# Front loads by need and a Fourier exchange to every sixteenth partition in a hybrid backbone layer

## What was changed

The loads of the first tiles of x wait for the last of the eight w_ada pieces instead of the fifth, and the wait of later ones for the last first-head weights is gone. The first head's weights come in two halves by input rows (512 columns each) instead of in three parts by columns, each half is centred by itself, and the first projection starts its first four products after the first half. The rotary tables (COS, SIN) are issued by GpSimd after the fourth pair of roots, once tile 9 of x is there, and c_M, c_CS and w_f after the whole normalisation. The order tables of head 0 (NORM_FIRST, NORM, EARLY0) are rearranged: squares of a group run ahead, some parts move to later or earlier steps. The exchange writes the 8 partitions r, r+16, ..., r+112 of Xs instead of the 8 neighbouring partitions 8r to 8r+7, and the constant c_M has its rows permuted to fit. All products are the same.

```diff
@@ -48,7 +48,7 @@
     KE = np.zeros((16, 4, 2, 2, 16))
     angE = 2 * np.pi * r * (64 + 128 * q) / 2048.0
     KE[:, 0, 1, 0], KE[:, 0, 1, 1] = np.cos(angE), -np.sin(angE)
-    c["c_M"] = np.concatenate([K.reshape(128, 128), K0.reshape(128, 128), KE.reshape(128, 32)],
+    c["c_M"] = np.concatenate([A.transpose(1, 2, 0, *range(3, A.ndim)).reshape(128, -1) for A in (K, K0, KE)],
                               axis=1).astype(np.float32)
     cc = np.arange(128)
     a128 = 2 * np.pi * ((cc[:, None] * cc[None, :]) % 128) / 128.0
@@ -326,9 +326,7 @@
     for u in range(20):
         g, t = u // 4, u % 4
         if u == 4:
-            q.wait_ge(("wada4",))
-        if u == 8:
-            q.wait_ge(("wing",))
+            q.wait_ge(("wada7",))
         if u >= 12:
             q.wait_ge(("xn0", u - 12))
         src = M.ctx[t // 2, t % 2 * 128:(t % 2 + 1) * 128, :]
@@ -358,8 +356,8 @@
         if r == 0:
             q.wait_ge(("score", b, 3, 3), ("QD", b, 3, 3))
         q.wait_ge(("X", b, r))
-        dma(out=M.Xs[0][8 * r:8 * r + 8, :, :], in_=M.X[r % 6][0:64, :]).then_inc(s.up("shuf%d" % (r % 6), b, r, 0, by=16), 16)
-        dma(out=M.Xs[1][8 * r:8 * r + 8, :, :], in_=M.X[r % 6][64:128, :]).then_inc(s.up("shuf%d" % (r % 6), b, r, by=16), 16)
+        dma(out=M.Xs[0][r::16, :, :], in_=M.X[r % 6][0:64, :]).then_inc(s.up("shuf%d" % (r % 6), b, r, 0, by=16), 16)
+        dma(out=M.Xs[1][r::16, :, :], in_=M.X[r % 6][64:128, :]).then_inc(s.up("shuf%d" % (r % 6), b, r, by=16), 16)
 
     def load_GG(b):
         q.wait_ge(("ggw",), ("state0", b, 3, 0), ("state1", b, 3, 15), ("S0c", b, 3))
@@ -429,14 +427,9 @@
     dma(out=M.ident, in_=M.cd["c_ident"]).then_inc(s.up("ident", by=16), 16)
     for k in range(8):
         dma(out=M.WADA[:, k, :], in_=wada_v[:, k, 0:2048]).then_inc(s.up("wada%d" % k, by=16), 16)
-    dma(out=M.WINR[0][:, :, 256:384], in_=win_v[:, :, 1280:1408]).then_inc(s.up("winv", by=16), 16)
-    dma(out=M.WINR[0][:, :, 0:256], in_=win_v[:, :, 1024:1280]).then_inc(s.up("winqk", by=16), 16)
-    dma(out=M.WINR[0][:, :, 384:512], in_=win_v[:, :, 1408:1536]).then_inc(s.up("wing", by=16), 16)
-    for out, in_ in ((M.COS, M.cd["c_cos"].rearrange("p (t d) -> p t d", t=NT)),
-                     (M.SIN, M.cd["c_sin"].rearrange("p (t d) -> p t d", t=NT)), (M.Mbf, M.cd["c_M"]),
-                     (M.CSbf, M.cd["c_CS"]), (M.wfbf, M.wf_d.rearrange("g c d -> c g d"))):
-        dma(out=out, in_=in_).then_inc(s.up("const", s.total.get("const", 0), by=16), 16)
-
+    for half in range(2):
+        part = slice(4 * half, 4 * half + 4)
+        dma(out=M.WINR[0][:, part, :], in_=win_v[:, part, 1024:1536]).then_inc(s.up("winr0" + "ab"[half], by=16), 16)
 
     e.memset(M.mhalf, -0.5).then_inc(s.up("mhalf"), 1)
     q.wait_ge(("mhalf",))
@@ -473,6 +466,10 @@
                 q.wait_ge(("xn0", 2 * k - 3))
             e.tensor_tensor(out=M.rs[k % 2], in0=M.ve[k % 2], in1=M.mhalf[:, 0:2], op=ALU.pow).then_inc(
                 s.up("rs0", k), 1)
+            if k == 3:
+                q.wait_ge(("xa9", 9))
+                dma(out=M.COS, in_=M.cd["c_cos"].rearrange("p (t d) -> p t d", t=NT)).then_inc(s.up("cos", by=16), 16)
+                dma(out=M.SIN, in_=M.cd["c_sin"].rearrange("p (t d) -> p t d", t=NT)).then_inc(s.up("sin", by=16), 16)
             if k == 7:
                 load_head(0, 1)
 
@@ -481,6 +478,8 @@
                 q.wait_ge(("xn0", 19))
                 dma(out=M.WADG, in_=wada_v[:, :, 2048:3072]).then_inc(s.up("wadg", by=16), 16)
                 load_head(0, 2)
+                for out, in_ in ((M.Mbf, M.cd["c_M"]), (M.CSbf, M.cd["c_CS"]), (M.wfbf, M.wf_d.rearrange("g c d -> c g d"))):
+                    dma(out=out, in_=in_).then_inc(s.up("const", s.total.get("const", 0), by=16), 16)
 
         def RT(h, p):
             part = slice(4 * p, 4 * p + 4)
@@ -614,7 +613,7 @@
 
         def AB():
 
-            q.wait_ge(("const", 64))
+            q.wait_ge(("const", 32))
             for half in range(2):
                 k = RING[0, "AB", half]
                 q.wait_ge(bank.take(k, "AB", 2 * half + 1))
@@ -653,22 +652,21 @@
                     s.up("st1", b, r - 1), 1)
 
         def P(h, t):
-            if (b, h, t) == (0, 0, 0):
-                q.wait_ge(("winqk",))
             if b:
                 q.wait_ge(("hT", t // 4, 5), ("hTa", t // 4, 7), ("cen", 1 if h >= 2 else 0, h))
             else:
-                q.wait_ge(("h0", GROUP_OF_X[t // 4], 1), ("h1", GROUP_OF_X[t // 4], 7), ("cen", 0, h))
+                q.wait_ge(("h0", GROUP_OF_X[t // 4], 1), ("h1", GROUP_OF_X[t // 4], 7))
+                q.wait_ge(("cen", 0, h) if h or t else ("cena",))
             k = MAIN[b, "P", h, t]
             q.wait_ge(bank.take(k, "qkv", b, h, t))
             for ic in range(8):
+                if (b, h, t, ic) == (0, 0, 0, 4):
+                    q.wait_ge(("cen", 0, 0))
                 ins = e.matmul(ps[k][:, 0:384], M.hT[:, ic, t * 128:(t + 1) * 128],
                                W(ic, 1024 + h * 512, 1408 + h * 512), start=ic == 0, stop=ic == 7)
             ins.then_inc(s.up("proj", b, h, t), 1)
 
         def RG(h, tg):
-            if (b, h, tg) == (0, 0, 0):
-                q.wait_ge(("wing",))
             k = MAIN[b, "RG", h, tg]
             q.wait_ge(bank.take(k, "sg", b, h, tg))
             for ic in range(8):
@@ -787,18 +785,19 @@
 HEAD0 = [("P", 0), ("P", 1), ("P", 2), ("P", 3), ("RG", 0), ("P", 4), ("P", 5), ("P", 6), ("P", 7), ("RG", 1),
          ("P", 8), ("P", 9), ("P", 10), ("P", 11), ("RG", 2), ("P", 12), ("P", 13), ("P", 14), ("P", 15), ("RG", 3)]
 NORM_FIRST = [("TAB",), ("SQ", 0), ("SQ", 1), ("RS", 0), ("SCL", 0), ("SCL", 1), ("SQ", 2), ("SQ", 3), ("RS", 1), ("XT", 0),
-              ("XT", 1), ("SCL", 2), ("SCL", 3), ("XT", 2), ("XT", 3), ("ADA",), ("CEN", 0), ("CENB", 0), ("EV", 0), ("SQ", 4), ("SQ", 5), ("RS", 2),
-              ("SCL", 4), ("SCL", 5), ("SQ", 6), ("SQ", 7), ("RS", 3), ("SCL", 6), ("SCL", 7)]
-NORM = {0: [("XT", 4), ("XT", 5)], 1: [("XT", 6), ("XT", 7), ("EV", 1)], 2: [("SQ", 8)], 3: [("SQ", 9), ("RS", 4)], 4: [("SCL", 8), ("SCL", 9)],
-        5: [("SQ", 10), ("XT", 8), ("XT", 9)], 6: [("SQ", 11), ("RS", 5)], 7: [("SCL", 10), ("SCL", 11), ("SQ", 12)],
-        8: [("XT", 10), ("XT", 11), ("EV", 2), ("SQ", 13), ("RS", 6)], 9: [("SCL", 12), ("SCL", 13), ("SQ", 14)],
-        10: [("XT", 12), ("XT", 13), ("SQ", 15), ("RS", 7)], 11: [("SCL", 14), ("SCL", 15), ("SQ", 16)],
-        12: [("XT", 14), ("XT", 15), ("EV", 3), ("SQ", 17), ("RS", 8), ("SCL", 16), ("SCL", 17)],
-        13: [("CP", 0), ("CK", 0), ("CV", 0), ("SQ", 18), ("SQ", 19), ("RS", 9), ("XT", 16), ("XT", 17), ("SCL", 18),
-             ("SCL", 19)], 14: [("S0", 0), ("XT", 18), ("XT", 19), ("EV", 4)]}
-EARLY0 = {5: [("R", 0)], 7: [("X", 0)], 9: [("QD", 0)], 10: [("R", 1)], 12: [("X", 1)], 13: [("QD", 1)],
-          15: [("R", 2), ("KV", 0, 0)], 16: [("ST", 0, 0), ("KV", 0, 1)], 17: [("X", 2), ("ST", 0, 1)],
-          18: [("QD", 2), ("R", 3), ("KV", 0, 2), ("SC", 0)], 19: [("PT", 0), ("X", 3), ("ST", 0, 2), ("SC", 1), ("PT", 1)]}
+              ("XT", 1), ("SCL", 2), ("SCL", 3), ("XT", 2), ("XT", 3), ("ADA",), ("EV", 0), ("CENTRE0",)]
+NORM = {0: [("SQ", 4)], 1: [("SQ", 5), ("RS", 2), ("SCL", 4), ("SCL", 5)], 2: [("SQ", 6)],
+        3: [("SQ", 7), ("RS", 3), ("SCL", 6), ("SCL", 7), ("XT", 4), ("XT", 5), ("XT", 6), ("XT", 7), ("SQ", 8), ("SQ", 9), ("EV", 1),
+            ("RS", 4), ("SCL", 8), ("SCL", 9)],
+        4: [("SQ", 10), ("SQ", 11), ("RS", 5), ("SCL", 10), ("SCL", 11)], 5: [("SQ", 12)], 6: [("SQ", 13), ("RS", 6)],
+        7: [("XT", 8), ("XT", 9), ("SCL", 12), ("SCL", 13)], 8: [("XT", 10), ("XT", 11), ("EV", 2), ("SQ", 14)],
+        9: [("SQ", 15), ("RS", 7), ("SCL", 14), ("SCL", 15)], 10: [("SQ", 16)], 11: [("SQ", 17), ("RS", 8)],
+        12: [("XT", 12), ("XT", 13), ("SCL", 16), ("SCL", 17)],
+        13: [("XT", 14), ("XT", 15), ("EV", 3), ("SQ", 18), ("SQ", 19), ("RS", 9), ("SCL", 18), ("SCL", 19)],
+        14: [("XT", 16), ("XT", 17), ("XT", 18), ("XT", 19), ("EV", 4), ("CP", 0), ("CK", 0), ("CV", 0)], 16: [("S0", 0)]}
+EARLY0 = {6: [("R", 0)], 8: [("X", 0)], 9: [("QD", 0)], 10: [("R", 1)], 12: [("X", 1)], 13: [("QD", 1)], 15: [("R", 2), ("KV", 0, 0)],
+          16: [("KV", 0, 1)], 17: [("X", 2), ("ST", 0, 0)], 18: [("ST", 0, 1), ("QD", 2), ("R", 3), ("KV", 0, 2), ("SC", 0)],
+          19: [("PT", 0), ("X", 3), ("ST", 0, 2), ("SC", 1), ("PT", 1)]}
 
 CONTEXT = {7: [("CP",)], 8: [("CK",)], 9: [("CV",)], 10: [("S0",)]}
 
@@ -1201,11 +1200,20 @@
 
         def CEN(h):
 
-            q.wait_ge(("winr%d" % h, b) if b or h else ("winv",))
-            wv = M.WINR[h][:, :, 256:384]
-            chain(e.tensor_reduce(out=M.wm, in_=wv, op=ALU.add, axis=mybir.AxisListType.X))
+            q.wait_ge(("winr%d" % h, b))
+            chain(e.tensor_reduce(out=M.wm, in_=M.WINR[h][:, :, 256:384], op=ALU.add, axis=mybir.AxisListType.X))
```

(14 more changed lines are left out.)

## The computation

```python
shift, scale, gate = adaln_params(c, w_ada, b_ada)       # silu(c) @ w_ada + b_ada, the same for c_ctx
h_c = modulate(rms_norm(ctx, g_pre), shift_c, scale_c)    # 256 context tokens
h = modulate(rms_norm(x, g_pre), shift, scale)            # 2048 tokens x 1024
f_in, f_gate, q, k, v, r_gate = split(h @ w_in)           # 3072 columns
q = axial_rotary(q, row, col) * QK_SCALE; k = axial_rotary(k, row, col)
ret = bidirectional_retention(q, k, v, decay_logit, st_fwd, st_bwd)   # 4 heads, 16 chunks of 128
mixed = real(fft2(f_in as (16, 2048, 4, 128), axes=(1, 3)))           # Fourier branch, per group of 128
y = concat([(mixed @ w_fourier) * silu(f_gate), group_norm(ret) * gn * silu(r_gate)]) @ w_out
out = x + gate * rms_norm(y, g_post)
```

## Baseline

| what | before |
|---|---|
| time, median of 3 runs | 704.44 us (704.08 to 705.87) |
| the profiled execution: its time, and its span on the slowest core | 706.74 us, 705.2 us |
| shortest and longest core of that execution | core 1: 694.0 us, core 7: 705.2 us |
| TensorE matmuls, busy | 598.0 us (85%) |
| VectorE, ScalarE, GpSimd, busy | 401.8, 362.2, 167.8 us |
| chain that ended last, by engine | PE 66%, DMA 11%, DVE 9%, issue 5%, ACT 5% |
| chain, largest transfers | R<-w_in 6%, R<-R 3% |

### Its profile

How to read it: one execution, slowest core, us unless ns; L and a number is a source line. 1 busy time by engine, 2 the same in 40 slices (tenths; PEclk the granted TensorE clock), 3 DMA queues, 4 the chain that set the end, 5 groups by cost and what they waited for, 6 DMA issues and landing times.

```text
span 705.2 us, 13840 instructions; the slowest of 8 cores (693.9 to 705.2 us)
## 1 busy us (share of the span) xinstructions
PE 598.0 (85%) x4272; PEld 355.4 (50%) x4272; DVE 401.8 (57%) x777; ACT 362.2 (51%) x876; POOL 167.8 (24%) x402
## 2 busy tenths in 40 slices
PE   0307857999979999999999999999999999769994
PEld 0304444665646757544444455665656666333441
DVE  3034657677577673413666546677676854233776
ACT  6034754473544655354677555475665656242332
POOL 6010222433323325200121121342424335000000
PEclk9999998999999999999999999999999999979997
DMA  8999359947063406750599985002000009740983
GB/s 189 178 208 276 125 61 143 216 124 87 1 102 80 122 1 99 150 171 0 145 209 213 158 125 80 1 2 87 35 2 1 2 16 135 103 108 1 294 294 158
DMA packets 32723, 79.38 MB, mean 113 GB/s; under 512 B 5382, under 2 KB 15878, under 8 KB 32524
## 3 DMA queue, kind: packets, MB, share of 16 engines
q0 software_dynamic: 17552, 28.88, 28.0%
q1 hardware_dynamic: 15100, 49.62, 25.9%
HBM read 77.99 MB, written 25.17 MB: 146 GB/s over the span
## 4 chain that ended last, share of the span: by engine, by line
PE 66%; DMA 11%; DVE 9%; issue 5%; ACT 5%; POOL 2%; DVEq 0%; SPq 0%; ACTq 0%; POOLq 0%
PE ps L665 18%; PE ps L743 15%; PE ps L542 7%; PE ps L646 7%; DMA R<-w_in 6%; PE ps L675 6%; ACT R L967 5%; DMA R<-R 3%; DVE R L1156 3%; DVE R L1164 3%; PE ps L695 2%; PE ps L685 2%; PE ps L598 1%; DMA R<-x 1%; DVE R L1161 1%
## 5 line engine op out<-in xcount | busy, mean ns | idle before, releaser
L967 ACT ACTIVATE R<-ps 128x128 bf16<-128x128 f32 (+5 forms) x494 | 247.0, 536 | 289.2 <-PE ps L665 110.8
L665 PE MATMUL ps<-R 128*128 128x384 bf16 x1024 | 189.7, 333 | 18.6 <-DVE R L1161 15.6
L665 PEld LDWEIGHTS ps<-R 128*128 128x128 bf16 x1024 | 98.3, 100 | 80.9 <-issue 26.2
L1156 DVE TENSOR_TENSOR R<-R 128x1024 bf16<-128x1024 bf16 (+4 forms) x186 | 115.5, 657 | 19.0 <-ACT R L967 11.8
L1156 DVE TENSOR_TENSOR R<-ps,R 128x512 bf16<-128x512 f32 (+2 forms) x114 | 72.2, 650 | 93.1 <-PE ps L572 56.2
L743 PE MATMUL ps<-R 128*128 128x512 bf16 x512 | 115.0, 383 | 2.6 <-DVE R L1164 2.2
L1164 DVE SCALAR_TENSOR_TENSOR R<-R,ps 128x128 f32<-128x128 f32 x240 | 82.9, 346 | 56.8 <-PE ps L695 27.7
L499 POOL CAST R<-R 128x128 bf16<-128x128 f32 x240 | 72.6, 306 | 164.6 <-DVE R L1164 164.6
L967 ACT ACTIVATE R<-R 128x512 bf16<-128x512 bf16 (+7 forms) x162 | 95.7, 629 | 13.0 <-DMA R<-x 6.4
L743 PEld LDWEIGHTS ps<-R 128*128 128x128 bf16 x512 | 49.6, 99 | 61.7 <-issue 6.1
L1164 DVE SCALAR_TENSOR_TENSOR R<-ps,R 128x512 bf16<-128x512 bf16 (+1 forms) x64 | 64.9, 1014 | 8.8 <-PE ps L724 5.4
(11 more groups left out here) (74 smaller groups left out, 499.8 us busy)
## 6 DMA issues: line engine op xcount, KB each, us to landing
R<-x SPq DMA_DIRECT2D x48, 512.0 KB, 8.3
out<-R POOLq DMA_DIRECT2D x16, 512.0 KB, 9.2
out<-R SPq DMA_DIRECT2D x16, 512.0 KB, 4.2
R<-w_in POOLq DMA_DIRECT2D x5, 1024.0 KB, 17.0
R<-w_ada POOLq DMA_DIRECT2D x8, 512.0 KB, 23.8
R<-R SPq DMA_DIRECT2D x64, 64.0 KB
R<-w_out POOLq DMA_DIRECT2D x16, 256.0 KB, 7.4
R<-ctx SPq DMA_DIRECT2D x4, 512.0 KB, 12.5
```

The lines of the kernel that those rows point to most:

```text
L665: ins = e.matmul(ps[k][:, 0:384], M.hT[:, ic, t * 128:(t + 1) * 128], W(ic, 1024 + h * 512, 1408 + h * 512), start=ic == 0, stop=ic == 7)
L967: return e.activation(out=out, in_=in_, func=func, **kw)
L1156: return e.tensor_tensor(out=out, in0=in0, in1=in1, op=op)
```

## Expected

TensorE was busy 85% of the span; the change was taken to act on its waits at the front and the Fourier exchange. 704.4 - 6 - 7 = 691.4 us; predicted 691.5, range 684 to 700.

## Measured

The edit saved 1.2% of the run time.

The changed kernel took 697.64 us (median of 4 runs, 697.28 to 698.03) against 704.84 us before (median of 4). The difference of the medians is 7.2 us. The ratio is 0.9880, with a 95% interval of 0.9833 to 0.9927, which is 5.1 to 11.8 us of 704.84. In some executions some cores run at a lower granted clock and the time is up to 8% longer; the times and ratios of the changed kernel and of the experiments leave those out.

A forecast was written before the change was run, and what follows sets the result against it.

The forecast's parts named there:

- 6 us for the front: Start of the kernel, to the last group's projection: earlier first projection and partly covered waits take 6 us off.
- 7 us for the exchange: Second Fourier exchange: 8 of TensorE's 9.06 us wait go on the slowest core, counted as 7 us off the maximum.
- The bound: At the exchange, the maximum can fall no further than to neighbouring cores; the shortest took 694.0 us against 705.2.
- The first projection 6 us earlier, its end 4 to 5: Front of the slowest core: first projection, begun at 53.67 us before, starts 6 us earlier and ends 4 to 5 earlier.
- The sub-estimate for the last w_ada piece: Front loads: with the next x tiles and tables held back, the last w_ada piece comes 3.5 us earlier.
- 2 us of that remain at the second group: Second group of tokens: held-back x arrives later, so perhaps only 2 us of the first projection's lead remain.
- Some 4 us covered before the last group: Later front: squares ahead and the context projection before the last group cover some 4 us of 3.89 and 3.17 us waits.
- The warning of the other side: First rotary: late x and tables stall VectorE some 8 us, exchanges no quicker, about 709 us; chance of slower 0.06.

The follow-up runs named there:

- the front alone: The changed kernel with the exchange and c_M put back as in the kernel before: 704.08 us (9 runs), ratio 0.9974.

## Looking back

### Why the prediction was right in its direction and too large in its size

The prediction was 691.5 us with a range of 684 to 700; the kernel took 697.64, inside the range and 6 us above the forecast. It took off 6 us for the front and 7 us for the exchange. The main cause of the measured 7.2 us is the exchange: that change alone made the kernel before run at 0.9915 of its time (interval 0.9883 to 0.9948), 6.0 of 704.4 us, and the front alone ran at 0.9974 (0.9944 to 1.0003), 1.8 us, which may be nothing. So the mechanism forecast for the exchange is what the runs show, and the term that failed is the front's.

**The exchange: right, and near in size.** The step was that transfers into 8 neighbouring partitions kept TensorE waiting up to 9.06 us, that spreading them would remove 8 us of it on that core, and that the time falls only as far as to the other cores. All waits went, on all cores (each of the eight had waited in one of the two exchanges, 0.40 to 9.06 us), since a packet of a transfer took 54 ns instead of 82 in the median. On the core that had waited longest, the way from the gate products to the second stage became 9.3 us shorter. Forecast 7 us, measured 6.0. The bound held: with the exchange alone the longest core of the profile fell 6.0 us (705.2 to 699.2) and the shortest only 1.7 (693.9 to 692.2).

**The first projection 6 us earlier, its end 4 to 5: right.** It started at a median of 46.1 us against 53.5, and ScalarE could begin its eviction (the copy out of PSUM) at 52.2 us against 56.3, 4.1 us earlier. The sub-estimate for the last w_ada piece, 3.5 us earlier, was too high: its product ended at 39.7 us against 41.4 (medians), 1.7 us. The rest came with the modulation no longer standing behind the centring and with starting on half the weights; no run separates these two.

**"2 us of that remain at the second group": this step failed.** The prediction reasoned that the held-back rows of x arrive later, and left out where the squares of the second group of four token tiles stand in ScalarE's order: behind the eviction of the first projection, which waits for the second half of the weights. The first of these tiles was there at 46.7 us (seen in a run with the same loads); the changed kernel squared it at 53.7 on that core. The second group started 1.9 us later than before, at 66.4 us (0.8 us later in the profile with the front alone). With the order of before put back it started at 60.7 us, 3.8 us earlier than in the kernel before, and so it was not the held-back x that took the lead in the changed kernel. The held-back x does cost something, as the prediction had it: even then the first square came at 46.5 us against 44.2.

**"Some 4 us covered before the last group": too large.** The context projection does cover the 3.17 us wait, but from third to fourth group the stretch shrank from 26.8 to 25.3 us, 1.5 us (24.5 and so 2.3 us in the profile with the front alone). The third group had started 2.5 us later than before (1.4 in that other profile), and the fourth started 1.0 us later than before (0.9 us earlier in the other).

**The warning of the other side, a stall of VectorE on late rotary tables, was real but small.** It was put at 8 us and given as the way to 709 us; VectorE waited 1.2 to 4.3 us for c_sin, the second of the two tables. With the tables loaded early that wait went and the kernel ran at 0.9832 of before, against 0.9880 for the change and 0.9915 for the exchange alone. With the squares early and the tables late the wait was 5.6 to 7.0 us, near the 8 of the warning. In the changed kernel it stayed small because VectorE itself came late to the rotary, at 74.1 us on one core against 63.7 with the order of before, and that is in part luck.

So the front changed one wait for three others: the second half of w_in, squares queued behind it, and a late table. Undoing the last two together gave 0.9855, no better in what the runs can tell than one alone (0.9832, 0.9852): the tables then go ahead of x, ScalarE waits 10.5 us for x instead of 4.9, and the old order takes 2.4 us longer from the third group to the fourth than the new one does with the tables early. With the tables early and the new order kept, the front was worth 5.9 us by the ratios (0.9832 against 0.9915), close to the 6 us forecast for it. What remains open is how much of its 7.4 us lead any order could keep.

### What to carry to other kernels

An earlier start is worth only what the next stages keep: follow each engine's in-order list past the first gain, and look for an instruction whose data are there but which stands behind one whose data are not. When a load is moved, ask which load it now stands in front of or behind. For small transfers into few partitions try a spread of the destination, where the consumer's constant can absorb the permutation for nothing, and judge it by the packets' time, not by the wait alone, since the wait differs from core to core (0.40 to 9.06 us here, on each core in one of its two exchanges).

### What the runs showed of the hardware

A stride of 4 in the destination was quicker (48 ns a packet) than one of 16 (54 ns), and both much quicker than neighbours (82 ns), at the same 32 transfers of 64 KB.

Cores that do the same work differed by several microseconds together with their granted clock. In the kernel with the new exchange alone, core 4 (span 699.2 us) and core 3 (693.9 us) both waited 3.12 us for VectorE at the same place of the third head; TensorE's timeline on core 4:

```profile
200.81 1.01 PE L685 MATMUL ps<-R 128*128 128x128 bf16 x8 [3.12 <-DVE R L1164]
```

and on core 3:

```profile
196.33 0.61 PE L685 MATMUL ps<-R 128*128 128x128 bf16 x8 [3.12 <-DVE R L1164]
```

The eight transposes took 1.01 us on one and 0.61 on the other. On core 4 the granted clock was 1.00 in the 7.6 us before the wait, in which TensorE was busy for 7.5, and 0.50, the lower of its two levels (1.2 GHz), from the end of the wait at 200.8 to 206 us. On core 3 it fell too, but later: it was 1.00 for the 0.7 us of the transposes, and 0.50 from 198 to 200 us. In the changed kernel core 3 had the same 3.12 us wait at 194.9 us, and its clock stayed at 1.00. So the same wait was followed by a low clock of some 6 us, of some 3, and of none. Over longer stretches the mean granted clock on core 4 was 0.89 from 180 to 210 us and 0.74 from 100 to 120 us, on core 3 0.94 and 0.78, and on core 3 of the changed kernel 1.00 in both.

Span times mean granted clock is 683.1 us for core 4 (699.2 and 0.977) and 682.8 for core 3 (693.9 and 0.984), so the 5.3 us between them go with the clock. Whether a low clock made the span longer or longer waits made the clock lower is not shown by these means. In the changed kernel the longest core had the lowest mean clock, together with one other (core 1: 696.5 us, 0.981), and the shortest the highest (core 3: 689.6 us, 0.989).
